# An uneven split of tokens over eight cores, with empty gather slots

## What was changed

Core 0 owns 46 tokens and the other seven own 30. One program serves all, so it has slots for the larger need: 60 in layer 0 and 46 in layer 1 (before: 62 and 32). Layer 1 computes 64 columns rather than 32. A table of the host adds 65536 to the expert numbers of positions for which a core has no token, and the gather's bounds check leaves such rows out; the slot's other instructions stay. On core 0, 46 slots of each layer have rows to gather; on the others, 60 and 30 (core 0's 14 empty slots of layer 0 stand behind the others of each half; the 16 of layer 1 on the other cores alternate with full ones, after 7 full ones in each half). The last modulation vector and the output are laid out for 64 rows, with five small matmuls inside layer 1's loop. Layer 1's first picks are turned after the second half of the scores, no longer ahead of it.

```diff
-OWN = SEQ // CORES
+OWN = (46,) + (30,) * (CORES - 1)
 WIN = 94
-OUT0 = (30, 62)
+OUT0 = (30, 30)
 Z0 = (0, 30)
-PEER0 = (32, 62)
+PEER0 = (34, 48)
+PAIR_ORDER = ([*range(7, 30), *range(7)],
+              [8, 9, 10, 11, 12, 13, 14, 0, 15, 1, 16, 2, 17, 3, 18, 4, 19, 5, 20, 6, 21, 7, 22])
+NO_EXPERT = 65536.0
...
-            half, pair = divmod(i, PAIRS[l])
+            half, turn_ = divmod(i, PAIRS[l])
+            pair = PAIR_ORDER[l][turn_]
...
+                    if z0 and g == GLU0:
+                        pool.memset(u[:, :, 0:z0], 0.0)
+                        pool.drain()
...
                             bass.IndirectOffsetOnAxis(ap=idx[:, half, pair:pair + 1],
-                                                      axis=0)).then_inc(gather_full[n % GBUF], 16)
+                                                      axis=0), bounds_check=EXPERTS - 1,
+                            oob_is_err=False).then_inc(gather_full[n % GBUF], 16)
...
-                    dve.tensor_copy(idx[:, half, 0:PAIRS[l]],
-                                    ps[:, PICK_BANK, half * 32:half * 32 + PAIRS[l]]).then_inc(idx_ready, 1)
+                    dve.tensor_tensor(idx[:, half, 0:PAIRS[l]],
+                                      ps[:, PICK_BANK, half * 32:half * 32 + PAIRS[l]], dead[:, l, 0:PAIRS[l]],
+                                      ALU.add).then_inc(idx_ready, 1)
...
                 project(l, Q1, h2, 0)
-                if l == DEPTH - 1:
-                    pe.wait_ge(ident4_ready, 1)
-                    turn_picks(0)
                 turn(l, Q1)
                 scores(1)
...
-                if l < DEPTH - 1:
-                    turn_picks(0)
+                turn_picks(0)
                 turn_gates(0)
...
+    def unused_slots(t, own):
+        table = np.full((P, DEPTH, 32), NO_EXPERT, np.float32)
+        for l, needed in enumerate((own + REACH, own)):
+            for a in range(2):
+                column = np.arange(PEER0[l] + a, WIN, 2)
+                used = (column >= WIN - needed) & (t[column] >= 0)
+                table[a * 64:(a + 1) * 64, l, :len(column)] = np.where(used, 0.0, NO_EXPERT)
+        return table.reshape(P, DEPTH * 32)
```

More of the change, by code:

```diff
@@ L91 @@
 NVEC = V_FG + KD
-NINPUT = NVEC + (KD + 1) * WIN + 64 * len(WINDOWS)
+NINPUT = NVEC + (KD + 1) * WIN + 64 * len(WINDOWS) + 32 * DEPTH
 def build(nc, inputs_dram, rows_dram, weights, experts, out):
@@ L109, in build @@
         mask = inputs[:, NVEC + KD * WIN:NVEC + (KD + 1) * WIN]
-        inv = inputs[:, NVEC + (KD + 1) * WIN:NINPUT].rearrange("p (w t) -> p w t", w=len(WINDOWS))
+        inv_flat = inputs[:, NVEC + (KD + 1) * WIN:NINPUT - 32 * DEPTH]
+        inv = inv_flat.rearrange("p (w t) -> p w t", w=len(WINDOWS))
+        dead = inputs[:, NINPUT - 32 * DEPTH:NINPUT].rearrange("p (l n) -> p l n", l=DEPTH)
         ident = sb("ident", [P, P])
         ident2 = sb("ident2", [P, 64])
-        ident4 = sb("ident4", [P, 32])
         group_mask = sb("group_mask", [P, DEPTH, 4])
@@ L160, in build @@
         squares = sb("squares", [P, 1])
-        x_rows, lanes, token_mean = vecs[:, 0:256], vecs[0:4, 256:384], mean_w[:, :]
+        x_rows, lanes, token_mean = vecs[:, 0:512], vecs[0:4, 512:768], mean_w[:, :]
+        of_group = inv_flat[:, 0:2 * P]
         red = sb("red", [P, WIN])
@@ L177, in build @@
         assert at[0] <= GBUF * CHUNK
-        fin = flat[:, 4 * D:4 * D + 256]
+        fin = flat[:, 4 * D:4 * D + 512]
         T_BANK, X_ROWS_BANK, MEAN_BANK, ADA_BANK = 4, 5, 6, 7
         SCORE_BANK, ROWS_BANK, V_BANK, CAST_BANK = 0, 2, 0, 2
-        PICK_BANK, GATE_AT = MEAN_BANK, 64
+        PICK_BANK, GATE_AT, GATE_ROWS_BANK = MEAN_BANK, 64, 1
+        ROWS_MAKE, ROWS_TAKE = 11, 12
         inputs_in = sem("inputs_in")
@@ L195, in build @@
         ident2_ready = sem("ident2_ready")
-        ident4_ready = sem("ident4_ready")
+        rows_made = sem("rows_made")
         c_ready = sem("c_ready")
@@ L330, in build @@
         TAIL = [(1, "ada", v, k) for _, v in BATCHES[6] for k in range(STEPS)]
-        TAIL_AT = {58: TAIL[0:1], 59: TAIL[1:2], 60: TAIL[2:4], 61: TAIL[4:5]}
+        TAIL_AT = {56: TAIL[0:1], 57: TAIL[1:2], 58: TAIL[2:4], 59: TAIL[4:5]}
         block = ctx.enter_context(nc.Block())
@@ L387, in _ @@
                 lo = o0 - POOL_BACK
+                if lo < z0:
+                    pool.memset(p_z[:, :, lo:z0], 0.0)
+                    pool.drain()
                 pool.tensor_tensor(p_z[:, :, lo:], p_z[:, :, lo:],
@@ L416, in _ @@
                     half, pair, _ = slot_of(l, i)
-                    if pair == 0:
+                    if i % PAIRS[l] == 0:
                         pool.wait_ge(idx_ready, 2 * l + half + 1)
@@ L535, in _ @@
                         act.wait_ge(x_rows_mm, 1)
-                        act.activation(x_rows, ps[:, X_ROWS_BANK, 0:256], ACT.Copy)
+                        act.activation(x_rows, ps[:, X_ROWS_BANK, :], ACT.Copy)
                     if g == Q1:
@@ L586, in _ @@
             dve.tensor_tensor(ident2[:, :], ident[:, 0:64], ident[:, 64:128], ALU.add).then_inc(ident2_ready, 1)
-            dve.drain()
-            dve.tensor_tensor(ident4[:, :], ident2[:, 0:32], ident2[:, 32:64], ALU.add).then_inc(ident4_ready, 1)
             dve.wait_ge(inputs_in, 16)
             def copy_mod(b):
-                n = 256 * len(BATCHES[b]) if b < len(BATCHES) - 1 else 512
+                n = 256 * len(BATCHES[b])
                 l, v = BATCHES[b][-1]
@@ L831, in _ @@
                     dve.wait_ge(mean_mm, DEPTH * 4)
[L832 to L835, removed]
+                    dve.tensor_copy(lanes.rearrange("p (q t) -> p q t", q=4),
+                                    ident[0:4, 0:4].unsqueeze(2).broadcast_to([4, 4, 64]))
+                    for i in range(2):
+                        for q in range(2):
+                            row = 32 * (2 * q + i)
+                            dve.tensor_copy(of_group[:, i * P + q * 64:i * P + (q + 1) * 64],
+                                            ident[:, row:row + 1].broadcast_to([P, 64]))
+                    dve.tensor_scalar(token_mean.rearrange("p (q t) -> p q t", q=2),
+                                      ident2[:, :].unsqueeze(1).broadcast_to([P, 2, 64]), 1.0 / D, None,
+                                      ALU.mult)
+                    dve.drain().then_inc(token_mean_ready, 1)
                 for i in range(TOKENS[l]):
@@ L851, in _ @@
                         take_mod(ADA_TAKE[l][i])
+                    if l == DEPTH - 1 and i == ROWS_TAKE:
+                        dve.wait_ge(rows_made, 1)
+                        dve.tensor_copy(ada_rows[:, :], ps[:, GATE_ROWS_BANK, :])
+                        dve.tensor_copy(product[:, 1, 512:1024], ps[:, ADA_BANK, :])
                 if l < DEPTH - 1:
@@ L862, in _ @@
                     dve.drain().then_inc(x_ready, 1)
-            gate_rows, gain_rows = ada_rows[:, 0:256], ada_rows[:, 256:512]
-            y_rows, y_squares = product[:, 0, 0:256], product[:, 0, 256:512]
+            gate_rows, gain_rows = ada_rows[:, :], product[:, 1, 512:1024]
+            y_rows, y_squares = product[:, 0, 0:512], product[:, 0, 512:1024]
             dve.wait_ge(v_mm, sum(TOKENS))
-            dve.tensor_tensor(y_rows, ps[:, V_BANK, 0:256], gate_rows, ALU.mult)
+            dve.tensor_tensor(y_rows, ps[:, V_BANK, :], gate_rows, ALU.mult)
             dve.drain()
@@ L902, in ada_step @@
                                          ring[:, chunk_slot(chunk), w:w + 256], start=(k == 0),
[L903 to L910, removed]
+                                         stop=(k == KD - 1))
                 last.then_inc(w_mm, 1)
@@ L1030, in scores @@
                     last.then_inc(score_mm, 1)
-                token_ident = {64: ident2, 32: ident4}[s]
                 def turn_picks(half):
@@ L1037, in turn_picks @@
                         last = pe.matmul(ps[a * 64:(a + 1) * 64, PICK_BANK, half * 32:half * 32 + PAIRS[l]],
-                                         pick_idx[:, half, :], token_ident[:, first:first + 2 * PAIRS[l] - 1:2],
+                                         pick_idx[:, half, :], ident2[:, first:first + 2 * PAIRS[l] - 1:2],
                                          start=True, stop=True)
@@ L1046, in turn_gates @@
                         last = pe.matmul(ps[a * 64:(a + 1) * 64, PICK_BANK, at_:at_ + PAIRS[l]],
-                                         pick_w[:, half, :], token_ident[:, first:first + 2 * PAIRS[l] - 1:2],
+                                         pick_w[:, half, :], ident2[:, first:first + 2 * PAIRS[l] - 1:2],
                                          start=True, stop=True)
@@ L1056, in _ @@
                     for j in range(KD):
-                        q, i = divmod(j, 2)
-                        last = pe.matmul(ps[q * 32:(q + 1) * 32, X_ROWS_BANK, i * P:(i + 1) * P],
-                                         x_t[:, j, WIN - OWN:], ident[:, :], start=True, stop=True)
```

(32 more changed lines are left out.)

## The program it belongs to

```python
for l in range(2):
    mod = silu(c) @ ada_w[l] + ada_b[l]              # 6 vectors of 1024
    h = rmsnorm(x) * (1 + sc1) + sh1
    za, zb, zp, zg = split(h @ w_in[l] + b_in[l])    # 5 x 1024 columns
    a = silu(layernorm(causal_conv31(za * sigmoid(zb)))) @ w_conv_out[l]
    b = grouped_linear(causal_pool(zp, (2, 4, 8, 16))) * pool_scale[l]
    x = x + g1 * ((sigmoid(zg0) * a + sigmoid(zg1) * b) @ w_out[l] + b_out[l])
    h = rmsnorm(x) * (1 + sc2) + sh2
    # PEER: per token 8 heads x 16 experts out of 128 x 128
    s = q(h) . keys ; top 16 of each half, top 16 of the sums, softmax -> gw
    x = x + g2 * sum(gw * gelu(u[expert] . h) * v[expert])
return rmsnorm(x)
```

## Where the time went without the edit

| what | value |
|---|---|
| measured time, median of 3 | 697.62 us (697.37 to 698.0) |
| the profiled execution's own time | 698.05 us |
| its span, slowest core (core 2) | 696.2 us |
| spans of the 8 cores | 691.7 to 696.2 us |
| mean granted TensorE clock, by core | 0.732 to 0.784 |
| TensorE matmul busy | 452.6 us, 65% |
| VectorE busy | 269.2 us, 39% |
| ScalarE / GpSimd busy | 132.1 us / 114.3 us |
| DMA | 230.15 MB, mean 331 GB/s |
| chain that ended last | DMA 67%, of it gathers 45% and weights 23%; TensorE 18% |
| last slot of layer 0, first gather of layer 1, end | 479.7, 577.7, 696.2 us |

### One profiled run, no edit

One profiled execution on the slowest core, in us unless ns is written; L12 is line 12 of the kernel. 1 busy time (PEld: TensorE's weight loads), 2 busy tenths in 40 slices (PEclk: granted clock), 3 DMA queues, 4 the chain that ended last, 5 costly groups with the idle time before them and its releaser, 6 DMA issues.

```text
span 696.2 us, 6989 instructions; the slowest of 8 cores (691.7 to 696.2 us)
## 1 busy us (share of the span) xinstructions
PE 452.6 (65%) x2514; PEld 164.9 (24%) x2514; DVE 269.2 (39%) x585; ACT 132.1 (19%) x437; POOL 114.3 (16%) x147
## 2 busy tenths in 40 slices
PE   0579985775932566756567665567896464766775
PEld 0233321231331111211112111112343222222221
DVE  1025890213377222322233323432394356434343
ACT  2001132302011101121111211222226102222222
POOL 1000051000021211222122311310013003222320
PEclk9779998688955757698875987998997765596555
DMA  8999999999999999999999999999999999999993
GB/s 253 342 342 340 345 318 345 338 344 341 329 344 338 340 339 330 338 341 338 343 329 341 336 342 343 332 334 341 328 340 337 341 344 327 329 340 336 344 343 127
DMA packets 31865, 230.15 MB, mean 331 GB/s; under 512 B 3540, under 2 KB 3668, under 8 KB 4056
## 3 DMA queue, kind: packets, MB, share of 16 engines
q1 hardware_dynamic: 18008, 130.17, 54.9%
q0 software_dynamic: 13680, 98.57, 42.2%
q10 hardware_dynamic: 144, 0.97, 0.5%
HBM read 229.57 MB, written 0.13 MB: 330 GB/s over the span
## 4 chain that ended last, share of the span: by engine, by line
DMA 67%; PE 18%; DVE 5%; issue 3%; ACT 3%; SPq 1%; DVEq 1%; POOL 1%; ACTq 0%; POOLq 0%
DMA gather<-in_experts,idx 45%; DMA ring<-in_weights 23%; PE ps L940 11%; PE ps L1108 3%; DVE product L843 2%; PE ps L955 1%; PE ps L901 1%; SPq L347 1%; PE ps L1028 1%; POOL gather L423 1%; ACT wz L574 1%; PE ps L1087 0%; ACT acts L567 0%; DVE red L622 0%; ACT rows_sb L483 0%
## 5 line engine op out<-in xcount | busy, mean ns | idle before, releaser
L843 DVE SCALAR_TENSOR_TENSOR product<-gather,ps 128x1024 f32<-128x1024 f32 x94 | 114.8, 1221 | 238.2 <-DMA gather<-in_experts,idx 236.2
L1108 PE MATMUL ps<-gather,wz 128*32 128x256 f32 (+1 forms) x504 | 118.6, 683 | 125.8 <-ACT wz L574 125.4
L940 PE MATMUL ps<-ring,gather 128*32 128x256 f32 (+2 forms) x768 | 148.5, 565 | 27.1 <-DMA ring<-in_weights 16.5
L423 POOL DMA_INDIRECT gather<-in_experts,idx x93 | 87.4, 939 | 396.3 <-PE ps L1108 252.0
L1087 PE MATMUL ps<-h_rows,sel 128*128 128x512 f32 x188 | 89.9, 570 | 0.0
L940 PEld LDWEIGHTS ps<-ring,gather 128*32 128x32 f32 (+2 forms) x768 | 52.5, 145 | 113.9 <-issue 81.4
L901 PE MATMUL ps<-ring,c_act 128*32 128x256 f32 x768 | 66.4, 483 | 13.3 <-DMA ring<-in_weights 13.3
L567 ACT ACTIVATE acts<-dots 128x1 f32<-128x1 f32 x94 | 19.1, 203 | 294.6 <-DVE product L843 294.6
L1108 PEld LDWEIGHTS ps<-gather,wz 128*32 128x32 f32 (+1 forms) x504 | 20.5, 146 | 177.6 <-ACT wz L574 176.2
L1087 PEld LDWEIGHTS ps<-h_rows,sel 128*128 128x128 f32 x188 | 37.7, 249 | 79.2 <-issue 39.8
L483 ACT ACTIVATE rows_sb<-ps 128x512 f32<-128x512 f32 (+2 forms) x21 | 12.3, 585 | 155.5 <-PE ps L940 151.8
(11 more groups left out here) (138 smaller groups left out, 227.5 us busy)
## 6 DMA issues: line engine op xcount, KB each, us to landing
ring<-in_weights SPq DMA_DIRECT2D x124, 1024.0 KB, 32.8
gather<-in_experts,idx POOLq DMA_INDIRECT x93, 22.0
inputs<-in_inputs ACTq DMA_DIRECT2D x1, 951.0 KB, 10.8
out_x<-gather SPq DMA_DIRECT2D x1, 128.0 KB, 1.7
gather<-in_experts,idx_single POOLq DMA_INDIRECT x2, 16.4
product<-in_rows SPq DMA_DIRECT2D x1, 8.0 KB
```

The source lines that it names most:

```text
L423: pool.indirect_dma_start(gather[:, n % GBUF, :], None, experts[l][:, :], bass.IndirectOffsetOnAxis(ap=idx[:, half, pair:pair + 1], axis=0 ...
L843: dve.scalar_tensor_tensor(product[:, 0, :].rearrange("p (b n) -> p b n", b=2), gather[:, n % GBUF, 0:D].rearrange("p (b n) -> p b n", b=2 ...
L940: last = pe.matmul(ps[part * count:(part + 1) * count, bank, 0:width], src[:, k, at_:at_ + count], ring[:, slot, w:w + width], start=(k == 0),
L1108: last = pe.matmul(ps[q * s:(q + 1) * s, V_BANK, 0:width], wz[:, n % NWZ, 63 - col:63 - col + s], gather[:, n % GBUF, D + q * width:D + (q ...
```

## On the chip

Run time went up by 8.2%.

The changed kernel took 756.35 us (median of 10, 753.48 to 757.13), the kernel before 697.95 us on the same chip (median of 10). The ratio is 1.0824, 95% interval 1.0808 to 1.0839: slower by 8.2%. The ratios in this document compare fast executions only, and can differ by some 0.2% from the quotient of the medians. The profiled execution has a span of 755.4 us on core 2; core 0, with 46 tokens, ends at 736.2 us and the other seven at 735.1 to 755.4.

A forecast was written before the change was run, and what follows sets the result against it. The prediction took DMA to bound the kernel before, but layer 1's arithmetic and then TensorE's pace to bound the changed one. First product 624, loop 124 and tail 6 make 754, less a little for clock: 750 us, range 722 to 775.

The forecast's parts named there:

- DMA idle ahead of layer 1's first gather: Before layer 1's gather loop: weights run out while arithmetic continues, leaving DMA idle for some 20 us.
- a loop at TensorE's pace: Layer 1's 46 slots, 16 without data: live and empty ones alternate, so DMA can't use the gap; 124 us.
- the two gathers that layer 0 saves: Layer 0: two gathers fewer bring its end forward by about 6 us.
- the two saved in layer 1: Layer 1: two gathers fewer don't count if the layer is no longer bound by DMA, as forecast.
- the queued weights run out: Layer 1 before its gathers: the ring limits its weights and runs out while the arithmetic is still going.
- the first product of layer 1: Start of layer 1's loop: the first dot comes at about 624 us instead of 592.67.
- The convolution: Layer 1's mixer: 8 more units, four more rounds and their drains, 19 us on VectorE's path.
- Sorting 4 rows of scores rather than 2: Layer 1's routing: sorting the additional rows adds 6 us a half.
- the three projections of 64 columns: Layer 1: CO, OUT and Q0, earlier hidden, cost about 8 us each with norms and copies between.
- 2.7 us a slot: Layer 1's loop: broadcast and sum on TensorE at the low clock, 124 us for 46 slots.
- Core 0 should end near the same: Core 0, with 46 live gathers in layer 1, was to end near the forecast 750 us.
- The way to 685 us: Rival: wider mixer hidden behind queued weights, empty slots free, only bytes count; four gathers fewer give 685 us; faster 0.04.

## Looking back

### Why the prediction was right, and where it was not

**The main cause.** The changed kernel is slower because layer 1 now works on 64 columns, and its mixer and routing come to their expert numbers so late that DMA has nothing left to move. The first gather of layer 1 is issued at 619.1 us instead of 577.7, though layer 0 ends 6.6 us earlier. From 600 to 620 us DMA moves 0 GB/s, where the kernel before had 343. With the width alone, every core back at 32 tokens and no slot empty, the kernel took 746.35 us against 705.48 on the same chip: 40.9 us, about seven tenths of the 58.4 us that the whole change cost on its own chip. What is left comes from the loop with its empty slots, less what the four saved gathers give back; the exact shares were not measured on one chip. The prediction named this mechanism: DMA idle ahead of layer 1's first gather (for some 20 us; it was 36), then a loop at TensorE's pace.

**Fewer bytes.** The prediction let only the two gathers that layer 0 saves count, for 6 us. Layer 0 ends 6.6 us earlier (473.1 against 479.7 us), so that step was right. What the two saved in layer 1 are worth in the changed kernel, where empty slots take their place, no run shows. They are not worthless in themselves: where no slot was empty, two slots fewer in each layer brought the time from 746.35 to 732.37 us, about twice what layer 0 gives.

**The ring hides only a part.** The prediction said that the queued weights run out while the arithmetic still goes on. They do. Weights may run ahead by 14 chunks and no more, and the gathers need numbers that come from the end of the mixer. In the kernel before the slack was about 13 us: with layer 1's convolution done twice, 19 us of VectorE's work, it took 711.76 us against 705.48. In the changed kernel there is hardly any: with half of layer 1's convolution left out it took 732.02 us against 747.7. The same 19 us are worth 6 on one side of the edge and 16 on the other.

**The delay was put too small.** The prediction put the first product of layer 1 at 624 us; it came at 637.95. Two of its terms were sized well. The convolution took 40.7 us (502.77 to 543.42) against 20.4 before, where 19 more were forecast. Sorting 4 rows of scores rather than 2 was to add 6 us a half; each half took 16.1 us instead of 9.9. What was mis-sized is, first, the three projections of 64 columns behind the convolution, at 8 us each. They took 10.5 us (the one out of the convolution), 8.6 (the mixer's output) and 10.9 (the first half of the queries), 30 us in matmuls alone, without the norms and copies between: 6 of the 14 us. About 3 more come from the convolution's later start, most of them from a projection ahead of it that took 9.82 us instead of 7.70. The last few are not split. TensorE's timeline of the changed kernel shows a projection of 64 columns at full clock, and the first and the third of the three:

```profile
498.72 7.09 PE L960 MATMUL ps<-ring,gather 128*64 128x512 f32 x32
...
551.36 10.52 PE L960 MATMUL ps<-ring,gather 128*64 128x512 f32 x32 [2.32 <-ACT gather L531]
...
584.51 10.90 PE L960 MATMUL ps<-ring,gather 128*64 128x512 f32 x32 [2.24 <-DVE gather L737]
```

The kernel before, a projection of 32 columns at full clock, and the same two of the three:

```profile
517.70 3.66 PE L940 MATMUL ps<-ring,gather 128*32 128x256 f32 x64
...
532.41 6.49 PE L940 MATMUL ps<-ring,gather 128*32 128x256 f32 x64 [2.19 <-ACT gather L515]
...
554.52 5.93 PE L940 MATMUL ps<-ring,gather 128*32 128x256 f32 x64 [1.74 <-DVE gather L723]
```

A projection of 32 columns is 64 matmuls of 256, four of them side by side, 3.66 us at full clock; one of 64 columns is 32 matmuls of 512, two side by side: 7.09 us at full clock, 10.52 at a granted clock of 0.66 (551:562). The Trainium skill, "TensorEngine Tiling (Array Packing)", section "When to Use Tiling", says that a free dimension of 32 on the left allows four column tiles and one of 64 two. By that rule the same weights, over twice as many columns, take twice as long, and the trace agrees: 7.09 against 3.66.

There was a wait that the prediction had not seen, too: TensorE stood still for 9.74 us ahead of 523.15, since VectorE reads the next group out of PSUM only behind the 19 us of the first half's convolution. It cost little. VectorE went through the convolution to its end at 543.42 us, and waited 0.70 us ahead of 547.23 for what came from this projection.

**The pace of the loop was put too slow.** The prediction took 2.7 us a slot at a low clock, 124 us for 46. Its own rows give 3.2 us at half clock and 1.8 at full, and 2.7 lies between them without a row of its own. From the first product to the last it was 107.6 us for 45 steps, 2.4 us each. TensorE's granted clock was 0.82 in 650:700 and 1.00 in 722:748, not the 0.50 of the kernel before in 650:680. At full clock the alternating slots go like this (TensorE's timeline, the changed kernel):

```profile
728.51 1.08 PE L1136 MATMUL ps<-gather,wz 128*64 128x512 f32 x4
729.52 0.73 PE L1102 MATMUL ps<-h_rows,sel 128*128 128x512 f32 x2
730.63 1.08 PE L1136 MATMUL ps<-gather,wz 128*64 128x512 f32 x4 [0.37 <-ACT wz L590]
731.64 0.73 PE L1102 MATMUL ps<-h_rows,sel 128*128 128x512 f32 x2
```

A pair takes 3.8 us (728.51 to 732.31), of which 3.6 are matmuls, while its one gather needs 3.1. So where empty slots alternate the pace was TensorE's, as forecast, and DMA fell to 0.70; but in 700:722, with seven full slots in a row, it was DMA's (0.99, 332 GB/s), which the prediction left out. It also put the last modulation vector at nothing. Its small matmuls hold TensorE for 3.8 us (668.8 to 672.5) and make one step of the loop 6.89 us long; no buffer comes free meanwhile, and DMA moves nothing from 672 to 677 us. That an empty slot costs at all is shown: with 30 slots rather than 46 the loop took 82.0 us, not 107.6 (103.7 on another chip). With 32 columns it cost less: 16 empty slots added to the kernel before cost 10 us.

**The sum held by luck.** The start of the loop was put 14 us too early, the loop 16 us too long and the tail 4 us too short (6 against 9.8). They cancel: the terms add up to 754 us, the prediction took off 4 for a better clock, and the kernel took 756.35. The range of 722 to 775 held the time and the direction was right, but the size was right for partly wrong terms.

**Core 0.** "Core 0 should end near the same" missed by 19 us: it ended at 736.2 us while core 2 needed 755.4. The prediction counted its 46 full slots in layer 1 and not its 14 empty ones in layer 0. Core 0 issues its first gather of layer 1 at 587.55 us, 31.6 us ahead of core 2, and its loop of 46 full slots takes 120.4 us, 12.8 more than core 2's. The cores are not balanced, and core 0 is not the one that sets the time.

**The other side.** The way to 685 us asked that the wider mixer stay hidden and empty slots be free. The first fails by 40.9 us, the second by 10 with 32 columns and by 22 to 26 with 64.

**What stays open.** The changed kernel took 756.35 us on one chip and 747.7 on another, while the kernel before differed by 2 us. Its first gather came 7 us earlier there; which of TensorE's clock phases does that was not isolated. How the delay of 48 us before the first gather splits beyond the convolution was read from timelines only.

### What to carry to other kernels

A kernel that is at 99% of its DMA rate is not free to compute more: a gather can't be queued before its indices are known, so measure how much queued transfer is left at that point. Here it was worth 13 us, and past it 16 of 19 us counted. Padding all cores to the largest share costs what the padded shape costs in every stage: a projection over 64 columns took 7.09 us where one over 32 took 3.66, on cores that need 30. A slot without data still takes its compute, and alternating it with full ones hides it only as far as the pair stays within the time of one transfer: a gather takes 3.1 us here, and the pairs took 3.35 us with 32 columns and 3.8 with 64. The Trainium skill, "DMA: Bandwidth & Descriptors", section "Rules for kernel authors", advises to issue a DMA early and wait for it late; the trace agrees where it can be done (a chunk of weights lands 31.4 us behind its issue in the median, and compute goes on meanwhile) and shows the limit where it can't (0 GB/s for 20 us).

### What had not been expected

- A gather whose rows are all left out is not nothing for the queue. The software queue had 13,680 packets with 94 gathers and 15,408 with 106 of which 16 are empty: 144 more for each of the 12 slots more. The HBM line of the profile's page also rises, from 229.57 to 242.19 MB, though DMA's bytes fall to 226.12; with four gathers fewer and the 16 empty ones counted at 1.05 MB each one gets 242.2. In the kernel before with 16 empty slots added it is 246.35 MB. DMA's time for this queue shows little of it: 41.5% of 714.8 us there against 42.2% of 696.2, that is 297 against 294 us, on two chips.

```profile
HBM read 242.19 MB, written 0.26 MB: 321 GB/s over the span
```

- TensorE was granted a better clock although it had more to do: 0.801 on the slowest core after, 0.769 before; 1.00 in the last stretch of the loop, busy for 22.8 of 26 us, where the kernel before had 0.50 in 650:680 with 21.9 of 30 us busy. Why is open.
